# Transposing queries, keys and attention outputs of a decoder trunk's first blocks by DMA from ScalarE's queue

## The diff under test

Blocks 2 to 6 of both layers get their queries and keys transposed by a DMA that ScalarE's queue issues, and blocks 4 to 6 their attention outputs too. TensorE's transposing matmuls and ScalarE's copies of them go, at the same places of the program orders. Blocks 0 and 1, and the attention outputs of blocks 1 to 3, stay on TensorE. Waits are added where the issuing queue changes.

```diff
 def turned(J):
-    made = [by_dma(l, o) for l in range(2) for o in range(NJOB[l])][:J]
+    made = [o >= 2 for l in range(2) for o in range(NJOB[l])][:J]
     return sum(made), len(made) - sum(made)
 def attended(Q):
-    made = [by_dma(l, o) for l in range(2) for o in range(1, NJOB[l])][:Q]
+    made = [o >= 4 for l in range(2) for o in range(1, NJOB[l])][:Q]
     return sum(made), len(made) - sum(made)
@@ tensor_program, first_tile (the same for 3 to 6, and in passage)
         warm(0, 44)
-        tr(0, 2)
         norm(n_mix(0, 1), 1, 4, 1)
...
         branch(0, 0, 5)
-        at(0, 4)
         branch(0, 0, 6)
@@ scalar_program
+    def turn(l, o):
+        J = J0[l] + o
+        a.wait_ge(m.v_qk, J + 1)
+        if queries(J - 1):
+            a.wait_ge(m.t_s, 2 * queries(J - 1))
+        if (l, o) == (1, 2):
+            a.wait_ge(m.d_tr, 16 * turned(J)[0])
+            a.wait_ge(m.d_at, 16 * attended(Q0[1])[0])
+        a.dma_start_transpose(out=m.qk2[:, J % 2, :].rearrange("p (a b) -> p a b", a=5), in_=m.qkn[:]).then_inc(m.d_tr, 16)
+
+    def turn_attention(l, o):
+        Q, tb = jq(l, o)[1], job_cols(l, o)[0]
+        a.wait_ge(m.v_pv, 3 * Q + 3)
+        a.dma_start_transpose(out=m.attnT[tile_of(l, o) % 2][:, :, tb:tb + 128], in_=m.attn_tm[:]).then_inc(m.d_at, 16)
@@ scalar_program, first_tile (the same for 3 to 6, and in passage)
         squares_qk(0, 3)
-        tr(0, 2)
+        turn(0, 2)
         squares(n_mix(0, 1), 5, 7)
...
         squares_qk(0, 6)
-        at(0, 4)
-        tr(0, 5)
+        turn_attention(0, 4)
+        turn(0, 5)
@@ sync_program, turn
         y.wait_ge(m.t_s, 2 * queries(J - 1))
+        if o == 7:
+            y.wait_ge(m.d_tr, 16 * turned(J)[0])
+            y.wait_ge(m.d_at, 16 * attended(queries(J - 1))[0])
         y.dma_start_transpose(out=m.qk2[:, J % 2, :].rearrange("p (a b) -> p a b", a=5), in_=m.qkn[:]).then_inc(m.d_tr, 16)
```

More of the change, by code:

```diff
@@ L720, in first_tile @@
         warm(7, 10)
-        tr(0, 3)
         pool_map(0, 0, 0, 2)
@@ L742, in first_tile @@
         branch(0, 0, 1)
-        tr(0, 4)
         gate(0, 0, 6)
@@ L773, in first_tile @@
         gate(0, 0, 12)
-        tr(0, 6)
         branch(0, 0, 10)
         gate(0, 0, 13)
-        at(0, 5)
         branch(0, 0, 11)
@@ L810, in first_tile @@
         pool_map(0, 1, 1, 2)
-        at(0, 6)
         branch(0, 0, 22)
@@ L985, in passage @@
         down(0, NFT - 1, 6, 11, NJ)
-        tr(1, 2)
         u(1, 0, 0)
@@ L991, in passage @@
         down(0, NFT - 1, 7, 11, NJ)
-        tr(1, 3)
         u(1, 0, 1)
@@ L1017, in passage @@
         gate(1, 0, 6)
-        tr(1, 4)
         branch(1, 0, 3)
@@ L1032, in passage @@
         branch(1, 0, 7)
-        at(1, 4)
         gate(1, 0, 8)
         gate(1, 0, 9)
-        tr(1, 5)
         branch(1, 0, 8)
@@ L1048, in passage @@
         branch(1, 0, 12)
-        tr(1, 6)
         gate(1, 0, 13)
@@ L1065, in passage @@
         branch(1, 0, 18)
-        at(1, 5)
         norm(n_mix(1, 2), 2, 3, 2)
@@ L1094, in passage @@
         pool_map(1, 1, 1, 2)
-        at(1, 6)
         wout(1, 0, 6)
@@ L1335, in first_tile @@
         vgate_gelu(0, 0)
-        tr(0, 3)
+        turn(0, 3)
         a.wait_ge(m.t_mn, 16)
@@ L1355, in first_tile @@
         squares_qk(0, 5)
-        tr(0, 4)
+        turn(0, 4)
         exp(0, 4, 0)
@@ L1375, in first_tile @@
         vgate_gelu(0, 1)
-        tr(0, 6)
+        turn(0, 6)
         gate(0, 0, 12)
         gate(0, 0, 13)
-        at(0, 5)
+        turn_attention(0, 5)
         vgate_squares(0, 1)
@@ L1400, in first_tile @@
         pool_map(0, 1, 0, 3)
-        at(0, 6)
+        turn_attention(0, 6)
         gate(0, 0, 22)
@@ L1514, in passage @@
         at(1, 1)
-        tr(1, 2)
+        turn(1, 2)
         exp(1, 2, 0)
         exp(1, 2, 1)
-        tr(1, 3)
+        turn(1, 3)
         a.wait_ge(m.t_dn, dn + 8)
@@ L1544, in passage @@
         squares_qk(1, 5)
-        tr(1, 4)
+        turn(1, 4)
         exp(1, 4, 0)
@@ L1553, in passage @@
         vgate_copy(1, 6)
-        at(1, 4)
+        turn_attention(1, 4)
         squares_qk(1, 6)
         gate(1, 0, 8)
-        tr(1, 5)
+        turn(1, 5)
         gate(1, 0, 9)
@@ L1566, in passage @@
         vgate_squares(1, 1)
-        tr(1, 6)
+        turn(1, 6)
         gate(1, 0, 13)
@@ L1576, in passage @@
         gate(1, 0, 17)
-        at(1, 5)
+        turn_attention(1, 5)
         gate(1, 0, 18)
@@ L1593, in passage @@
         gate(1, 1, 1)
-        at(1, 6)
+        turn_attention(1, 6)
         pool_map(1, 1, 0, 3)
```

## The computation

```python
D_MODEL, BATCH, SEQ, DEPTH, HEAD_DIM, D_FF = 1024, 2, 8192, 2, 64, 2816   # 8 query heads, 2 kv heads, window 128
for l in range(DEPTH):
    h = rms_norm(x, norm1[l])
    z = h @ w_in[l]
    x_pool, q, k, v, u_s, v_s, gates = jnp.split(z, splits, axis=-1)
    y_a = pool_mixer(x_pool, w_pool[l], pool_scale[l]) @ w_proj_a[l]
    q = apply_rope(rms_norm(q.reshape(B, S, N_Q_HEADS, HEAD_DIM), q_norm[l]), cos, sin)
    k = apply_rope(rms_norm(k.reshape(B, S, N_KV_HEADS, HEAD_DIM), k_norm[l]), cos, sin)
    y_b = swa_attention(q, k, v, sinks[l]) @ w_proj_b[l]
    y_c = spatial_gating(u_s, v_s, w_s[l], b_s[l], sgu_v_norm[l]) @ w_proj_c[l]
    g = jax.nn.sigmoid(gates).reshape(B, S, N_BRANCHES, D_MODEL)
    merged = g[:, :, 0] * y_a + g[:, :, 1] * y_b + g[:, :, 2] * y_c
    x = x + merged @ w_out[l]
    h = rms_norm(x, norm2[l])
    up = causal_dwconv(h @ w_up[l], conv_w[l], conv_b[l])
    gate, val = jnp.split(up, 2, axis=-1)
    x = x + (jax.nn.silu(gate) * val) @ w_down[l]
```

## Baseline

| | us |
|---|---|
| median of 3 runs | 1881.57 |
| the profiled execution | 1881.16 |
| its span, slowest core | 1880.1 |
| PE busy | 1840.3 (98%) |
| DVE busy | 1366.8 (73%) |
| ACT busy | 893.5 (48%) |
| chain that ended last | PE 93%, DMA 3%, DVE 1%, issue 1%, ACT 1% |

### One profiled run, no edit

How to read it: one execution, slowest core, us unless ns; L and a number is a source line. 1 busy time by engine, 2 the same in 40 slices (tenths; PEclk the granted TensorE clock), 3 DMA queues, 4 the chain that set the end, 5 groups by cost and what they waited for, 6 DMA issues and landing times.

```text
span 1880.1 us, 37393 instructions; the slowest of 8 cores (1872.9 to 1880.1 us)
## 1 busy us (share of the span) xinstructions
PE 1840.3 (98%) x11830; PEld 1059.9 (56%) x11830; DVE 1366.8 (73%) x2556; ACT 893.5 (48%) x1523; POOL 176.9 (9%) x167
## 2 busy tenths in 40 slices
PE   6999999999999999999998999999999999999999
PEld 4665555555555555555554755555575555555555
DVE  4877777775786949495976876777669686859594
ACT  3554453443462626262644634535436363636362
POOL 3211101012200000000103110110121000000000
PEclk9999999999999999999999999999999999999999
DMA  9962312319993030302964423123299811111102
GB/s 190 174 121 69 102 51 78 99 17 192 186 187 116 1 115 1 115 1 75 182 135 87 84 71 115 35 89 92 57 189 194 163 56 54 55 55 55 54 19 59
DMA packets 134285, 178.06 MB, mean 95 GB/s; under 512 B 36944, under 2 KB 103760, under 8 KB 134096
## 3 DMA queue, kind: packets, MB, share of 16 engines
q0 software_dynamic: 32000, 63.68, 21.4%
q1 hardware_dynamic: 100800, 111.30, 20.2%
q10 hardware_dynamic: 1296, 0.69, 0.1%
HBM read 197.88 MB, written 34.64 MB: 124 GB/s over the span
## 4 chain that ended last, share of the span: by engine, by line
PE 93%; DMA 3%; DVE 1%; issue 1%; ACT 1%; SPq 0%; DVEq 0%; POOL 0%; ACTq 0%; POOLq 0%
PE ps L655 34%; PE ps L668 17%; PE ps L606 16%; PE ps L640 6%; PE ps L624 6%; PE ps L475 3%; PE ps L462 3%; PE ps L489 2%; PE ps L443 2%; PE ps L592 2%; DMA Wq<-wq 1%; PE ps L512 1%; DMA xna<-xw 1%; PE ps L526 1%; DMA qk<-qkn 1%
## 5 line engine op out<-in xcount | busy, mean ns | idle before, releaser
L655 PE MATMUL ps<-hF,Wup 128*128 128x438 bf16 (+3 forms) x3520 | 648.3, 342 | 0.0
L1825 DVE SCALAR_TENSOR_TENSOR acc<-ps,vecs_s,acc 128x436 f32<-128x436 f32 (+3 forms) x880 | 530.1, 650 | 45.8 <-ACT acc L1274 43.7
L1274 ACT ACTIVATE acc<-ps,vecs_s 128x436 f32<-128x436 f32 (+3 forms) x440 | 308.7, 703 | 444.3 <-PE ps L655 438.3
L655 PEld LDWEIGHTS ps<-hF,Wup 128*128 128x128 bf16 x3520 | 341.3, 97 | 293.2
L606 PE MATMUL ps<-hM,Wgp 128*128 128x384 bf16 (+3 forms) x2304 | 389.0, 313 | 1.0 <-ACT th L1264 1.0
L668 PE MATMUL ps<-gT,Wdn 128*128 128x436 bf16 (+3 forms) x1760 | 318.6, 341 | 0.0
L606 PEld LDWEIGHTS ps<-hM,Wgp 128*128 128x128 bf16 x2304 | 221.9, 98 | 122.0 <-issue 4.8
L668 PEld LDWEIGHTS ps<-gT,Wdn 128*128 128x128 bf16 x1760 | 170.0, 97 | 144.1 <-issue 0.5
L1793 DVE SCALAR_TENSOR_TENSOR th<-th,ps 128x384 f32<-128x384 f32 (+3 forms) x288 | 148.8, 518 | 113.7 <-PE ps L624 102.6
L1264 ACT ACTIVATE th<-ps 128x384 f32<-128x384 f32 (+3 forms) x288 | 132.1, 464 | 170.5 <-PE ps L606 133.1
L1843 DVE TENSOR_TENSOR xf<-ps,xf 128x436 f32<-128x436 f32 (+3 forms) x80 | 47.6, 596 | 162.3 <-PE ps L668 162.3
(11 more groups left out here) (146 smaller groups left out, 1533.6 us busy)
## 6 DMA issues: line engine op xcount, KB each, us to landing
Wup<-wup POOLq DMA_DIRECT2D x44, 512.0 KB, 27.9
Wgp<-wgp POOLq DMA_DIRECT2D x16, 1024.0 KB, 26.0
x<-xr SPq DMA_DIRECT2D x72, 192.0 KB, 2.1
Wdn<-wdn POOLq DMA_DIRECT2D x16, 704.0 KB, 60.9
xr<-xw SPq DMA_DIRECT2D x40, 192.0 KB, 3.9
xf<-x SPq DMA_DIRECT2D x32, 218.0 KB, 3.1
x<-xf SPq DMA_DIRECT2D x32, 218.0 KB, 2.4
xf<-x SPq DMA_DIRECT2D x32, 205.0 KB, 3.7
```

Source lines behind the costliest of these rows:

```text
L655: i = t.matmul(ps[:, b, 0:w], lhsT=m.Wup[j][:, gv, kc, :], rhs=m.hF[:, kc, 0:w], start=(kc == 0), stop=(kc == 7))
L1274: a.activation(out=m.acc[:, v % 3, gv, 0:w], in_=ps[:, (2 * v + gv) % 5, 2:2 + w], func=AF.Identity, scale=m.vecs[:, l, 62 + ch * 3 + 2:62 ...
L1825: v.scalar_tensor_tensor(out=acc, in0=ps[:, (2 * q + gv) % 5, k:k + w], scalar=m.vecs[:, l, 62 + ch * 3 + k:62 + ch * 3 + k + 1], in1=acc, ...
```

## On the chip

Change in run time: +2.5%.

The changed kernel took 1930.22 us in the median against 1881.36 beside it; the ratio of the two is 1.0253, with a 95% interval of 1.0233 to 1.0274. It is slower by 2.5%, about 49 us. The ratio leaves out two of the changed kernel's five executions and one of the other's, which took 2052 to 2157 us with the cores of one die at a lower granted clock. The profiled execution has a span of 1925.8 us on its slowest core.

The account below looks back on a forecast made before the run. It took TensorE, nearly full (chain of waits 93% PE), and new waits before it as the bound: 1881.6 - 6.5 (matmuls) + 14.5 (opening) + 1 (passage) = 1890.6 us; predicted 1890.5, range 1877 to 1912.

Parts of the forecast that it names:

- way to the other side: Opening: DMAs land in 2.6 us under load too, filler matmuls cover them, waits cost some 2 us; 1877 us, no separate chance.
- The TensorE work removed, 6.5 us: TensorE's stream: ten query/key transpositions at 0.44 us (4.4 us) and six of attention outputs (2.1 us) go, 6.5 us together.
- The landing in the opening, 5 to 8 us: Opening, under weight loads: a transposition lands in 5 to 8 us, so block 2's scores start at 60.5 instead of 56.4.
- a load of 130 KB with 13.0 us: Opening, DMA engines 90% busy until 94 us: a 130 KB load takes 13.0 us, against 3.9 for 192 KB over the run.
- its own sum: Block 2 in the opening: ready at 52.8, plus 1.2 of issue and 6.5 of landing, gives scores at 60.5 us.
- 14.5 for the opening before the saving: Opening: added waits of 13 to 16 us over blocks 2 to 6, entered in the sum as 14.5 us.
- Blocks 4 to 6, 5 to 8 us together: Opening, last three blocks by DMA: 5 to 8 us later together, since other matmuls stand between.
- The passage, 1 us: Passage between the layers: quieter DMA engines, so added latency costs 1 us.
- The price of 0.5 us more on ScalarE for each issue: ScalarE: loses a 0.704 us copy, gains a 1.2 us issue each time, about 0.5 us more, mostly unseen by PE.

## Review

### Why the prediction was wrong: late landings under the weight loads, taken at half their length

**The cause of the outcome.** The kernel is 49 us slower because TensorE waits for DMA transpositions in front of the scores: 46.9 us against 2.3 before, on the slowest core. A transposition of 128x640 takes 2.6 us to land when the DMA engines are quiet and 13 to 14 us while GpSimd's weight loads hold all sixteen of them, mostly because its 672 small packets alternate one for one with weight packets of 2 KB. Three of the opening's five transpositions, and one in the passage between the layers, are issued into such loads. Added to the old kernel with TensorE not waiting for them, such transpositions landed in 14.0, 18.2 and 15.1 us under the loads and in 2.6 after them. With the Wout load held back by one wait the transposition of block 6 landed in 2.6 us instead of 13.2, and the ratio went from 1.0253 to 1.0196. With six of the ten transpositions of queries and keys given back to TensorE, the opening's five and the passage's late one, it was 1.0027.

**Direction: right.** The prediction forecast a slower kernel, by the right mechanism: latency in front of scores outweighs the matmuls that go. It named the loaded DMA engines as the place. Its way to the other side, a landing in 2.6 us under load as well, did not occur.

**The TensorE work removed, 6.5 us: right in size, and drowned.** 74 matmuls went, and their two groups are 6.5 us shorter (10.0 to 3.5 us). TensorE was still busy 4.5 us longer, so by my estimate some 11 us (4.5 + 6.5) were lost to a slower clock: after 9 us without work the granted clock was 0.57, and eight matmuls that take 1.05 us took 1.94. The prediction had no term for that.

**The landing in the opening, 5 to 8 us: this is the step that failed.** The prediction had a load of 130 KB with 13.0 us in that stretch in front of it, and shortened it on a guess. It also added 1.2 us of issue to the landing, though a landing is counted from the start of the issue: block 2's was issued at 50.27 us and had landed 13.6 us later, at 63.9. Without that and with 13.6 in place of 6.5 its own sum gives 52.8 + 13.6 = 66.4 us, ten later than the 56.4 of before; measured were 14.1 us from ready block to scores against 3.6, so 10.5 later. All five landings were 13.6 and 14.0 us for blocks 2 and 3, 2.6 and 3.8 for blocks 4 and 5, and 13.2 for block 6. TensorE's waits were 11.2, 9.9, none, 1.8 and 10.1 us, 33.0 in all, where the prediction had 4, 4 and 5 to 8 together. With the clock's loss the first feed-forward matmul of core 0 started 31.0 us later (519.5 against 488.5 us), and that of core 4, the slowest, 36.0 us later (523.9 against 487.9), where the sum had 14.5 for the opening before the saving.

The trace shows what the transposition pays for. For some 4 us after the issue none of its packets moves. From 55 to 62 us its queue and that of the weight loads then move nearly equal numbers of packets, some 83 each in a microsecond, and on quiet engines 457 of the small ones go in one. Why the first packet is so late under load is left open. The Trainium skill, DMA: Bandwidth & Descriptors, section Queues, rings and completion order, says that each DMA engine goes round robin between its queues packet by packet; the trace agrees, with 87 weight packets against 86 from 58 to 59 us. So a transfer's time under load goes with its number of packets more than with its bytes: 160 KB copied in 128 packets landed in 7.4 us, part of which was a wait behind a transposition in the same queue, and transposed in 672 packets in 14.0. With a third queue at work, landings of 17.1 and 18.2 us were measured. Another page of the Trainium skill, Advanced Engine Details and Errata, section X-Bar Transpose (TRN2), says that "TRN2 transpose DMAs are as fast as regular DMAs". On loaded engines these two measurements differ by a factor of 1.9 at least, and the measurement decides.

**Blocks 4 to 6, 5 to 8 us together: too low, and for another reason than distance.** The prediction expected less here because other matmuls stand between. Block 4 landed early only because the delay of blocks 2 and 3 had moved it past the end of the loads. With blocks 2 and 3 back on TensorE, block 4 was issued 20 us earlier, landed in 17.1 us, and TensorE waited 14.3 us for it; the ratio fell only to 1.0204. Block 5 stayed early there (4.2 us), issued at 111.3 us after block 4's delay. Block 6, in turn, was late by a load that the schedule triggers: GpSimd issues Wout once it has done block 6's norm, so that load starts just ahead of the block's transposition (118.3 and 125.1 us on core 0). All in all these three cost 11.9 us of waiting (1.8 and 10.1).

**The passage, 1 us: too low.** It was called quieter, which slices of 47 us with 4 tenths of DMA seem to show. From the first to the last matmul of the feed-forward part core 0 took 1364.9 us against 1357.9, so 7.0 more; 6.1 are the wait for block 4 of layer 1, which landed in 9.6 us beside the weights of that layer (711 packets of them in the 10 us from 1062). On core 4 it is 1368.1 us against 1357.1, so 11.0 more, with a landing of 11.4 us. The opening's 36.0 and these 11.0 make 47.0 us, the growth of that core's span (47.1). The rows, after and before, first of core 0 and then of core 4 (ns min/median/max, first and last start):

```profile
L655 PE MATMUL ps<-hF,Wup x3520: 334/342/351, 519.5 to 1884.4; 128*128 128x438 bf16 x79, 128*128 128x412 bf16 x78, 128*128 128x410 bf16 x20, 128*128 128x436 bf16 x19
```

```profile
L655 PE MATMUL ps<-hF,Wup x3520: 334/342/351, 488.5 to 1846.4; 128*128 128x438 bf16 x79, 128*128 128x412 bf16 x78, 128*128 128x410 bf16 x20, 128*128 128x436 bf16 x19
```

```profile
L655 PE MATMUL ps<-hF,Wup x3520: 333/342/352, 523.9 to 1892.0; 128*128 128x438 bf16 x79, 128*128 128x412 bf16 x78, 128*128 128x410 bf16 x20, 128*128 128x436 bf16 x19
```

```profile
L655 PE MATMUL ps<-hF,Wup x3520: 334/342/351, 487.9 to 1845.0; 128*128 128x438 bf16 x79, 128*128 128x412 bf16 x78, 128*128 128x410 bf16 x20, 128*128 128x436 bf16 x19
```

**The price of 0.5 us more on ScalarE for each issue: no cost seen.** ScalarE was busy 46% of the span, and with the transpositions of blocks 2 and 3 issued by SyncE's queue they landed as late (14.2 and 14.9 us) and the kernel was as slow (1933.6 us beside 1883.0 to 1887.5). That is no measurement of the 0.5 us by itself; it may be part of the 0.2 to 0.3% below.

**What stays open.** With only DMAs that meet no loads in front of scores the kernel was still 1.0021 to 1.0027 times as long as before, where their saving in matmuls had been expected to bring it to 1.00. One late attention output, which held VectorE for 4.3 us, was the first reason offered; with layer 0's attention outputs back on TensorE, 1.0021 is within the interval of 1.0027 (1.0015 to 1.0039).

### What to carry to other kernels

The latency of a DMA is that of the moment of issue: read landing times only from a stretch where the other queues are as busy as they will be there, and beside a queue of bulk loads count packets before bytes. Before a DMA replaces a few matmuls on a path to the next scores, look which large loads are in flight at that microsecond on the new schedule, and which load the new schedule will start just then; one wait that held such a load brought 0.6% here (1.0253 to 1.0196). A saving of 6.5 us of matmuls that opens holes of 10 us on TensorE also pays in its clock.

### What the runs showed that was not expected

A queue that fills the DMA engines with 2 KB packets slows a transposition of 672 small ones from 2.6 us to between 13 and 18, though the transposition needs just 8.5% of the engines in that time. In the middle of such a landing the queues move packet for packet, 87 against 86 in a microsecond, and before it there are some 4 us in which the transposition moves nothing. The granted clock was 0.57 in a hole of 9 us and was still 0.58 over the 7 us after it.
